# Expert layer rebuilt as 25 units of 32 slots: each expert's weights are read once, and 17 weight tiles per step are copied in SBUF by three engines

**Profiler page.** One profiled execution on the slowest core, in us unless ns is written; L12 is line 12 of the kernel. 1 busy time (PEld: TensorE's weight loads), 2 busy tenths in 40 slices (PEclk: granted clock), 3 DMA queues, 4 the chain that ended last, 5 costly groups with the idle time before them and its releaser, 6 DMA issues.

```text
span 1293.7 us, 25634 instructions
## 1 busy us (share of the span) xinstructions
PE 1239.7 (96%) x10957; PEld 1059.2 (82%) x10957; DVE 773.7 (60%) x1276; ACT 526.8 (41%) x739; POOL 54.2 (4%) x104
## 2 busy tenths in 40 slices
PE   6999899999999999999999899999999999999995
PEld 2666698799999986777977899987999878887774
DVE  1676648754444457784686833333333349879896
ACT  1352244363333325443343433222332238667762
POOL 7000021000000000000400000000000000000000
PEclk9999999999999999998999799999999999999998
DMA  9764855875544563458342688899998999989990
GB/s 314 256 224 169 250 181 210 293 223 164 163 155 147 187 191 115 157 200 242 120 133 74 223 296 268 278 373 338 316 306 303 372 336 382 320 279 337 351 322 37
DMA packets 208537, 310.72 MB, mean 240 GB/s; under 512 B 8421, under 2 KB 140799, under 8 KB 203304
## 3 DMA queue, kind: packets, MB, share of 16 engines
q1 hardware_dynamic: 196352, 298.23, 67.4%
q10 hardware_dynamic: 12072, 10.86, 3.0%
HBM read 302.76 MB, written 6.30 MB: 239 GB/s over the span
## 4 chain that ended last, share of the span: by engine, by line
PE 49%; DVE 4%; ACT 1%; issue 1%; ACTq 0%; DVEq 0%
PE bank L1245 7%; PE bank L1138 7%; PE bank L1140 7%; PE bank L1139 7%; PE bank L1168 5%; PE bank L1170 5%; PE bank L1169 5%; PE bank L1309 1%; PE bank L1952 0%; PE bank L1984 0%; DVE lo L2631 0%; PE bank L1807 0%; DVE lo_raw L2855 0%; PE bank L1909 0%; DVE UTL L3154 0%
## 5 line engine op out<-in xcount | busy, mean ns | idle before, releaser
L894 DVE TENSOR_TENSOR lo_raw<-raw,hi 128x2048 fp32r<-128x2048 f32 (+3 forms) x84 | 170.8, 2047 | 91.3 <-ACT hi L2075 90.7
L1138 PE MATMUL bank<-UH,hi 128*128 128x288 f32 x704 | 210.6, 299 | 2.0 <-DVE UL L2619 1.8
L1140 PE MATMUL bank<-UL,hi 128*128 128x288 f32 x704 | 207.0, 294 | 0.0
L2075 ACT ACTIVATE hi<-raw 128x2048 fp32r<-128x2048 f32 (+3 forms) x84 | 144.6, 1723 | 57.5 <-PE bank L1170 29.6
L1139 PE MATMUL bank<-UH,lo_raw 128*128 128x288 f32 x512 | 151.5, 296 | 0.0
L2631 DVE TENSOR_TENSOR lo<-raw,hi 128x2048 fp32r<-128x2048 f32 (+1 forms) x42 | 95.8, 2281 | 86.1 <-ACT hi L2351 48.6
L1138 PEld LDWEIGHTS bank<-UH,hi 128*128 128x128 f32 x704 | 132.2, 188 | 5.8 <-issue 3.2
L1140 PEld LDWEIGHTS bank<-UL,hi 128*128 128x128 f32 x704 | 132.5, 188 | 0.0
L1139 PE MATMUL bank<-UH,lo 128*128 128x288 f32 x416 | 122.7, 295 | 0.0
L1426 PE MATMUL bank<-UM,raw 128*128 128x288 f32 x416 | 106.2, 410 | 0.0
L1426 PEld LDWEIGHTS bank<-UM,raw 128*128 128x128 f32 x416 | 77.5, 191 | 26.3 <-issue 6.6
(11 more groups left out here) (531 smaller groups left out, 2635.3 us busy)
## 6 DMA issues: line engine op xcount, KB each, us to landing
raw<-in_w_ada_dram SPq DMA_DIRECT2D x48, 1024.0 KB, 7.3
raw<-in_w_exp_up_dram SPq DMA_DIRECT2D x34, 1024.0 KB, 9.5
raw<-in_w_exp_gate_dram SPq DMA_DIRECT2D x32, 1024.0 KB, 7.8
raw<-in_w_in_dram SPq DMA_DIRECT2D x28, 1024.0 KB, 8.3
raw<-in_w_exp_down_dram SPq DMA_DIRECT2D x24, 1024.0 KB, 5.8
raw<-in_w_exp_down_dram SPq DMA_DIRECT2D x16, 768.0 KB, 7.6
raw<-in_w_ff_gate_dram SPq DMA_DIRECT2D x11, 1024.0 KB, 5.6
raw<-in_w_ff_up_dram SPq DMA_DIRECT2D x11, 1024.0 KB, 5.5
```

What stands on the lines that cost most here:

```text
L894: dve.tensor_tensor(lo_x[g % XRAW][:, 0:XG[g][2] * XG[g][3]], x_raw(g), hi_x[XN[g] % XSPLIT][:, 0:XG[g][2] * XG[g][3]].bitcast(F32), ALU.s ...
L1138: pe.matmul(out, wh, xh, start=start, stop=False)
L1140: return pe.matmul(out, wh, xl, start=False, stop=stop)
L2075: act.activation(hi_x[q][:, 0:XG[g][2] * XG[g][3]], x_raw(g), ACT.Copy).then_inc(S("x_hi_made"), 1)
```

**Starting point.**

- time, median of 3 runs: 1292.05 us (1290.38 to 1296.54)
- profiled execution, its span: 1293.7 us
- TensorE busy: 1239.7 us (96%)
- VectorE busy: 773.7 us (60%)
- ScalarE busy: 526.8 us (41%)
- GpSimd busy: 54.2 us (4%)
- read from HBM: 302.76 MB, 239 GB/s over the span

**Reference program.**

```python
D_MODEL = 1024; D_FF = 2816; N_EXPERTS = 8; TOP_K = 2; D_EXPERT = D_FF // 2

def moe_ffn(u, w_router, b_router, w_gate, w_up, w_down):
    logits = (u @ w_router).astype(F32) + b_router.astype(F32)
    probs = jax.nn.softmax(logits, axis=-1)
    top_p, top_i = lax.top_k(probs, TOP_K)
    top_p = top_p / jnp.sum(top_p, -1, keepdims=True)
    gates = jnp.sum(jax.nn.one_hot(top_i, N_EXPERTS, dtype=F32) * top_p[..., None], axis=-2)
    y = jnp.zeros(u.shape, F32)
    for e in range(N_EXPERTS):
        h = jax.nn.silu(u @ w_gate[e]) * (u @ w_up[e])
        y = y + gates[..., e:e + 1] * (h @ w_down[e]).astype(F32)
    return y.astype(u.dtype)
```

**Modification.** The layer's slots become 25 units of 32: one for each expert, and 17 "moving" units that take what does not fit, each with an expert known only after routing. The work runs in 70 steps; a step is one 128-row slice of gate, up or down weights of all eight experts, 512 columns wide (384 in the last third of gate and up), loaded by two DMAs of up to 1 MB from fixed addresses into one of three ring slots. For the moving units the slice of the right expert is copied inside SBUF at a register offset: seven copies of a step on ScalarE, eight on VectorE, two (8 and 14) on GpSimd. TensorE then multiplies in plain float32, without the high and low parts, four units side by side in its columns: seven sets a step, six of four units and one of a single unit spread over the columns. A ring slot is loaded again when the first sets and all copies of its step are done; a copy waits for its weights and for the same set of the step before. The router no longer ranks experts. The core of the diff:

```diff
+UNIT = 32
+MOVING = 2 * N // UNIT - 1
+NSLOT = (NE + MOVING) * UNIT
...
-DENSE = 2
-CAPS = [min(N, 2 * N // (r + 1)) for r in range(NE)]
-CAPS = [c + c % 2 for c in CAPS]
-SLOTS = []
-SLOT_OFF = {}
-SPREAD = []
-WMAX = max(CAPS[DENSE:])
...
+ACT_COPIES = list(range(1, 14, 2))
+POOL_COPIES = [8, 14]
+DVE_COPIES = [j for j in range(MOVING) if j not in ACT_COPIES + POOL_COPIES]
...
+def copied(js, s, t):
+    return len(js) * s + sum(set_of(j) <= t for j in js)
...
+        def weights(s, j):
+            if j < NE:
+                return XW[:, s % RING, j, 0:width(s)]
+            return CPU[:, 0:width(s)] if j == NE + MOVING - 1 else CP[:, j - NE, 0:width(s)]
+        def x_loaded(engine, s, half):
+            engine.wait_ge(S(f"x_full{(2 * s + half) % RAW}"), 16 * (s // RING + 1))
...
-                        sp.dma_start(x_raw(g).rearrange("p (k n) -> p k n", k=kk),
-                                     src.rearrange("o (k p) n -> p (o k) n", p=P)).then_inc(S(f"x_full{g % XRAW}"), 16)
...
+                    w_of = {'gate': ins['w_exp_gate'], 'up': ins['w_exp_up'], 'down': ins['w_exp_down']}
+                    for s_, (kind, c, k_) in enumerate(XS):
+                        for half in range(2):
+                            g = 2 * s_ + half
+                            if s_ < RING:
+                                name, v = slot_freed(g)
+                                sp.wait_ge(S(name), v)
+                            else:
+                                sp.wait_ge(S("x_set"), SETS * (s_ - RING) + 1 + half)
+                                sp.wait_ge(S("act_copied"), len(ACT_COPIES) * (s_ - RING + 1))
+                                sp.wait_ge(S("dve_copied"), len(DVE_COPIES) * (s_ - RING + 1))
+                                sp.wait_ge(S("pool_copied"), len(POOL_COPIES) * (s_ - RING + 1))
+                            src = w_of[kind][0, PER * half:PER * half + PER, k_ * P:k_ * P + P, 512 * c:512 * c + width(s_)]
+                            sp.dma_start(XW[:, s_ % RING, PER * half:PER * half + PER, 0:width(s_)],
+                                         src.rearrange("e p n -> p e n")).then_inc(S(f"x_full{g % RAW}"), 16)
...
+            unit = {j: pool.value_load(XID[0:1, j:j + 1], min_val=0, max_val=NE - 1) for j in POOL_COPIES}
+            pool.wait_ge(S("nst_stored"), 64 * DEPTH)
+            for s_ in range(NX):
+                for j in POOL_COPIES:
+                    if s_ > 0:
+                        pool.wait_ge(S("x_set"), SETS * (s_ - 1) + set_of(j) + 1)
+                    x_loaded(pool, s_, 0)
+                    x_loaded(pool, s_, 1)
+                    pool.tensor_copy(weights(s_, NE + j).unsqueeze(1),
+                                     XW[:, s_ % RING, bass.ds(unit[j], 1), 0:width(s_)]).then_inc(S("pool_copied"), 1)
...
+                    def set_waits(s_, t):
+                        kind, c, k_ = XS[s_]
+                        if t < NE // PER:
+                            x_loaded(pe, s_, t)
+                        else:
+                            pe.wait_ge(S("act_copied"), copied(ACT_COPIES, s_, t))
+                            pe.wait_ge(S("dve_copied"), copied(DVE_COPIES, s_, t))
+                            pe.wait_ge(S("pool_copied"), copied(POOL_COPIES, s_, t))
...
+                    def unit_set(s_, t):
+                        kind, c, k_ = XS[s_]
+                        set_waits(s_, t)
+                        x_ = HX if kind == 'down' else UG
+                        for q in range(PER if t < SETS - 1 else width(s_) // P):
+                            if t < SETS - 1:
+                                u = PER * t + q
+                                to, w_ = bank[t][UNIT * q:UNIT * q + UNIT, 0:width(s_)], weights(s_, u)
+                            else:
+                                u = PER * t
+                                to, w_ = bank[t][UNIT * q:UNIT * q + UNIT, 0:P], weights(s_, u)[:, q * P:q * P + P]
+                            mm = pe.matmul(to, x_[:, k_, UNIT * u:UNIT * u + UNIT], w_, start=(k_ == 0), stop=(k_ == LASTK[kind]))
+                        mm.then_inc(S("x_set"), 1)
...
+                    def scatter(b, c, t):
+                        v = slice(c * P, c * P + ROWS[c])
+                        pe.matmul(bank[b][0:ROWS[c], :], ST[:, t, v], YH[:, t, :], start=(t == 0), stop=False)
+                        return pe.matmul(bank[b][0:ROWS[c], :], ST[:, t, v], YL[:, t, :], start=False, stop=(t == SETS - 1))
+                    def out(c):
+                        pe.wait_ge(S("yl_made"), SETS)
+                        for t in range(SETS):
+                            mm = scatter(7, c, t)
+                        return mm
...
+                    for s_ in range(NX):
+                        for t in range(SETS):
+                            unit_set(s_, t)
+                            if (s_, t) in AT7:
...
+                    def copy(s_, j):
+                        act.copy(weights(s_, NE + j).unsqueeze(1),
+                                 XW[:, s_ % RING, bass.ds(unit[j], 1), 0:width(s_)]).then_inc(S("act_copied"), 1)
...
+                    def copy(s_, j):
+                        dve.tensor_copy(weights(s_, NE + j).unsqueeze(1),
+                                        XW[:, s_ % RING, bass.ds(unit[j], 1), 0:width(s_)]).then_inc(S("dve_copied"), 1)
```

More of the change, by code:

```diff
@@ L96 @@
[L96 to L113, removed]
@@ L125 @@
[L125 to L163, removed]
@@ L166, in columns @@
[L166 to L194, removed]
@@ L197 @@
[L197 to L210, removed]
+SETS = 7
+PER = P // UNIT
+assert NE + MOVING == PER * (SETS - 1) + 1
+WIDTH = [512, 512, 384]
@@ new lines, with width @@
+RING = 3
+XS = [(kind, c, k) for c in range(len(WIDTH)) for kind in ('gate', 'up') for k in range(KT)]
+XS += [('down', h, k) for h in range(2) for k in range(XT)]
+NX = len(XS)
+LASTK = {'gate': KT - 1, 'up': KT - 1, 'down': XT - 1}
+DOWN0 = XS.index(('down', 0, 0))
+DOWN1 = XS.index(('down', 1, 0))
+ACT_COPIES = list(range(1, 14, 2))
+POOL_COPIES = [8, 14]
+DVE_COPIES = [j for j in range(MOVING) if j not in ACT_COPIES + POOL_COPIES]
+def width(s):
+    return WIDTH[XS[s][1]] if XS[s][0] != 'down' else 512
@@ new lines, in set_of @@
+def set_of(j):
+    return NE // PER + j // PER
+def copied(js, s, t):
+    return len(js) * s + sum(set_of(j) <= t for j in js)
+AT7 = {(2, t): ('mask', t) for t in range(SETS)}
+AT7[3, 0] = ('share',)
+for _c in range(len(WIDTH)):
+    for _t, _at in enumerate(((1, 0), (1, 2), (1, 4), (1, 6), (2, 1), (2, 3), (2, 5))):
+        AT7[2 * KT * (_c + 1) + _at[0], _at[1]] = ('turn', _c, _t)
+for _x in range(6):
+    AT7[DOWN0 + 3 + _x // 3, 2 * (_x % 3)] = ('rest', _x % 3, _x // 3)
+for _h in range(2):
+    for _x in range(2):
+        AT7[(DOWN0 + 5, DOWN1 + 6)[_h], 2 * _x] = ('gate', _h, _x)
@@ L213 @@
+for _c in range(3):
+    AT7[DOWN1 + 2 + _c, 0] = ('out', _c)
+IN7 = [('iota',)] + [AT7[_at] for _at in sorted(AT7)]
+UG_CUT = (0, NSLOT // 2, NSLOT)
+NUG = 2 * KT
+ROWS = [min(P, N - c * P) for c in range(3)]
+ROUTER_PE = ("logits_made", "logits_turned", "placed")
+ROUTER_DVE = ("logits_shifted", "sel_made")
 FIRST3 = (7, 0)
@@ L798, in program @@
             lo_x.append(nc.alloc_sbuf_tensor_at(f"lo_raw{i}", [P, BLK], F32R, offset=raw_at + 4 * BLK * i))
[L799 to L804, removed]
+        XW = nc.alloc_sbuf_tensor_at("XW", [P, RING, NE, 512], F32, offset=raw_at)
@@ L1784, in step @@
                     turn_u(3)
-                    for v, u in enumerate(UG_ORDER):
-                        d, c0, c1 = u // 2, UG_CUT[u % 2], UG_CUT[u % 2 + 1]
+                    for v in range(NUG):
+                        d, c0, c1 = v % KT, UG_CUT[v // KT], UG_CUT[v // KT + 1]
                         if v == 0:
@@ L2037, in step @@
[L2037 to L2045 removed]
+                    def set_waits(s_, t):
[6 more added lines that the diff above has]
+                            pe.wait_ge(S("pool_copied"), copied(POOL_COPIES, s_, t))
+                        if s_ == 0 and t < 4:
+                            pe.wait_ge(S("ug_read_dve" if t % 2 else "ug_read_act"), KT - 1 + t // 2)
+                        if k_ == 0 and kind == 'up':
+                            pe.wait_ge(S("gate_read"), SETS * c + t + 1)
+                        elif s_ > 0 and k_ == 0 and kind == 'gate':
+                            pe.wait_ge(S("up_read"), SETS * (c - 1) + t + 1)
+                        elif k_ == 0 and c == 0 and kind == 'down':
+                            pe.wait_ge(S("up_read"), SETS * 2 + t + 1)
+                            pe.wait_ge(S("h_turned"), SETS * 2)
+                        elif k_ == 0 and kind == 'down':
+                            pe.wait_ge(S("yl_made"), t + 1)
+                        if s_ == DOWN0 + KT and t == 0:
+                            pe.wait_ge(S("h_turned"), SETS * 3)
@@ new lines, in mask @@
+                    def mask(t):
+                        for c in range(NTT):
```

(219 more changed lines are left out.)

908 lines of the change are left out of this document (137 added, 771 removed).

**Forecast.** The prediction took the DMA weight stream as the bound, VectorE close behind: first sets at about 748 us, 132 MB in 372 us to 1120, some 38 us for the end, 20 us for bubbles and clock: 1180 us, range 1145 to 1245.

**Outcome.** The edit saved 7.8% of the run time.

| | before | after |
|---|---|---|
| time, median | 1292.31 us (4 runs) | 1192.7 us (4 runs, 1189.02 to 1194.33) |
| ratio to before, 95% interval | | 0.922, 0.9199 to 0.9242 |
| profiled execution, its span | 1293.7 us | 1190.4 us |
| TensorE busy | 1239.7 us | 1119.3 us |
| read from HBM | 302.76 MB | 268.16 MB |

The change makes the kernel about 100 us faster. The time lies in the forecast range, 13 us above the forecast 1180 us.

The account below looks back on a forecast made before the run.

Parts of the forecast that it names:

- the weight stream sets the time: Changed expert layer: the DMA stays the bound at 5.9 us a full step, VectorE close behind at 5.5 us.
- TensorE's step: Full step of the changed expert layer: about 3.6 us for six and a quarter sets, 7.2 us at half clock.
- 528 narrow matmuls: Pricing of TensorE's step: 18.9 us over 528 is 36 ns each, 143 ns for four side by side of 128 columns.
- the stream of 132 MB: Expert weights left after the first three steps: loading takes 372 us, from about 748 us to 1120.
- 20 us for what lies between the steps: Expert layer: 20 us added for bubbles between gate, up and down, and for TensorE's clock.
- The clock was forecast to fall: Expert layer: TensorE's clock, 0.50 after an idle stretch before, may fall again as TensorE now waits; within the 20 us.
- The first three steps did load early: Before the expert layer: the first three steps, 6.3 MB, load in the old gap around 710 us.
- 748 forecast: Start of the expert layer: first sets at about 748 us, as the gather of tokens stays, partly at half clock.
- ScalarE's copy: Each full step: half of 1054 ns and a little more per copy, 4.3 us for seven.
- bounds of 690 and 1548 ns: Each full step: VectorE's eight copies at most 0.69 us each, 5.5 us; GpSimd's two at most 1548 ns each, 3.1 us.
- The way to the slow side: Expert steps: GpSimd's copies three times slower beside VectorE's, two take 9.3 us and set the pace; about 1370 us.

**Why the prediction came out near the time, with the wrong bound.**

**The main cause of the outcome: TensorE has 112 us less to do.** In the stretch where the experts are computed, TensorE was busy 518.75 of 520 us before and 406.59 of 412 us after. The stretch is 108 us shorter; it begins 12 us later than before, and what follows it is 7 us shorter, together the 103 us between the two profiled spans. The two experts computed densely for all 288 tokens, and the three passes over high and low weight parts, are replaced by 800 slots in plain float32, four units side by side. The kernel before with 25.6 MB of its weight reads taken out, and TensorE's work kept, took as long as before (ratio 1.0013, 0.9993 to 1.0033); with 70 us of matmuls taken out it became 39 us faster. Both cuts lie in the stage of the two dense experts; for the 194 us behind it, TensorE as the bound is read from the trace (no idle time, and loads that wait for it) and not tested. The changed kernel with half of its weight loads from the fourth step on taken out kept its 5.37 us a step and, within the intervals, its time (0.9189 of before, against 0.922); with 22 us of its matmuls taken out it became 14 us faster.

**The bound was named wrongly.** The prediction said that the weight stream sets the time of the changed expert layer, and it priced the steps by their bytes, 132 MB at about 355 GB/s. The windows of the kernel before showed TensorE without idle time beside a DMA share of 0.96 to 1.04; of these two full resources the prediction kept the stream as the bound, because it put TensorE's step at 3.6 us beside 5.9 us for the stream's. The reads count only as the second bound: the kernel before with less matmul work and full reads gained 39 us, with less of both 56 us, and the cut in reads alone nothing. The change cut both, and in the changed kernel the loads held the steps up by about 3 us in all. How much of the 100 us would be left with the lighter TensorE and the old reads was not run.

**The term that was mis-sized is TensorE's step: 3.6 us forecast, 5.37 us measured.** The prediction took 528 instructions of a row for 528 narrow matmuls; in the kernel after, 768 matmuls stand in the trace as 1536 instructions, two for each plain float32 one, and the row of the kernel before counts the same way (its two units of 32 slots need 352 such matmuls for gate and up, and its trace has 704). Counted so, the same row (18.9 us for 264 matmuls) gives by the prediction's own scaling some 7.2 us a step at full clock, an estimate that would have put TensorE above the stream's 5.9 us. Measured, a set of four units at 512 columns takes 0.86 us, between the 0.57 us of the prediction and the 1.15 us of that estimate: the scaling from 128 to 512 columns was off too, the other way. With six and a quarter sets of 0.86 us, TensorE and not the DMA sets the step.

**That the time came near was luck: two errors cancelled.** The forecast had 372 us for the stream of 132 MB and 20 us for what lies between the steps, 392 us. From the last set of the first step to the last set of the 70th the trace has 407 us. Of these, 53 full and 16 narrow steps at 5.37 and 4.09 us are 350 us, 22 less than forecast: the stream, put at 5.9 us a step, delivers what the 5.37 us of TensorE ask for, 390 GB/s. The other 57 us stand where 20 were set aside, and the sum is only 15 us off. The longest piece is one step of 20.3 us, 15 too long, in which the slots' shares are worked out by many small matmuls, at last at a granted clock of 0.50 (1.2 of 2.4 GHz), while copies and then loads stand still. The rest is masks, turning the hidden values, the scatter of the first output half and other small matmuls, nearly all TensorE's work: with half of the loads taken out it shrank by 3 us. The clock was forecast to fall because TensorE would wait; in the steady steps it never waited and the clock stayed at 1.00, and it fell where TensorE was busy without a break on matmuls of three columns and one (7.00 of 7 us at 0.50).

**What held.** The first three steps did load early, and the first sets began at 751.3 us against 748 forecast. ScalarE's copy took 618 ns against 620. VectorE's took 482 ns and GpSimd's 857 ns, under their bounds of 690 and 1548 ns. The way to the slow side, GpSimd slowed by VectorE until it sets the pace, did not come: with its two copies moved to VectorE the kernel took 1192.96 us, against 1192.7. Where they run doesn't matter to the time while all copying engines wait for TensorE.

On reading such a profile, the Trainium skill, page "Perfetto Trace Analysis", section "Identifying the Most-Contended Engine", warns that the busy share of matmuls is a poor measure of how close TensorE is to its peak, and names two others instead, the share of peak arithmetic reached and the busy share of weight loads. Here the weight loads were busy 449.52 of 520 us before but only 177.88 of 412 us after, and taking loads from HBM away left the time of either kernel where it was: for this kernel of narrow stationary tiles the measurement goes against reading that low share as a sign that another engine is the bound. Taking work away settled it.

**What to carry to other kernels.**

Where an engine shows no idle time and the DMA share is near one, neither row names the bound; cut one without the other and time it, stage by stage, and expect the second to hold back part of any gain on the first. Before pricing a matmul from a row, count how many instructions the program should have issued: a float32 matmul may be two rows' worth. Add up TensorE's work outside the regular steps as carefully as the step itself: here it was 57 of 407 us.

**What the hardware showed that was not expected.**

- VectorE's copies get slower beside GpSimd's: 482 ns on average with two copies a step on GpSimd, 422 ns with none. In the expert stretch the two copies moved to GpSimd relieved VectorE of 17 us only (253.00 against 269.84 us) while costing GpSimd 111 us. The Trainium skill, page "SBUF — State Buffer", section "SBUF: two separate sides", says that GpSimd and certain VectorE operations, float32 copies within SBUF among them, take turns on a shared port pair, the loser waiting out the whole instruction. The trace agrees that they hinder each other: between 880 and 920 us the median of VectorE's wide copies was 427 ns and the longest 840 ns, where with no copy on GpSimd the longest was 428 ns.
- A plain float32 set of four 32-column matmuls, each with 512 moving columns of its own, repeated at 0.86 us without a gap at a granted clock of 1.00.
- With one set in seven of the changed kernel at half width, the stream of 2 KB rows held 386 GB/s over 40 us at a DMA share of 1.05.
